# Output projection of an SSD mixer as 512x512 blocks, three of them inside the group iterations and five between the last group's scan steps

## The edit

The output projection's weights are cut into 8 blocks of 512 rows by 512 columns: block (p, half) takes the y of groups 2p and 2p+1 and gives one half of the columns. Blocks (0,0), (0,1) and (1,0) are computed in the iterations of groups 4, 5 and 6, after the third projection of each, into one of the three banks of the projections, and VectorE adds each to x at once. The other five stay behind the last iteration: (1,1) and (2,0) whole, (3,0) and (3,1) each in two parts, (2,1) whole between them. Their order in the stream and in the split buffers follows. The extra raw slots take other blocks, the order of splits on ScalarE and VectorE changes, the state outputs of the last group are moved from ahead of the addition to x to behind it, and the transposes of the new x for the first MLP use other banks.

```diff
-EXTRA = ((31,), (34, 43), (37, 46), (38, 47))
+EXTRA = ((31,), (36, 45), (39, 48), (40, 49))
+O_AT = {4: (0, 0), 5: (0, 1), 6: (1, 0)}
...
+    for g in range(GROUPS):
+        order += [("bc", g), ("x", g)] + ([("o", *O_AT[g])] if g in O_AT else []) + [("z", g)]
+    return order + [("o", 1, 1), ("o", 2, 0), ("o", 3, 0), ("o", 3, 1), ("o", 2, 1)]
...
+            def out_products(p, half, bank, k0, k1, start, stop):
+
+                b = o_block(p, half)
+                block_ready(b)
+                w = weights(b, 4)
+                for k in range(k0, k1):
+                    pe.wait_ge(ylo_done, 2 * p + k // 2 + 1)
+                    mm = three(ps[:, bank, :], [t[:, 4 * p + k, :] for t in (yT_hi, yT_lo)], [q[:, k, :] for q in w],
+                               start and k == k0, stop and k == k1 - 1)
+                if k1 == 4:
+                    mm.then_inc(o_done, 1)
+                return mm
...
+                    if i == 2 and g in O_AT:
+                        bank_free(pe, UNITS.index((g, "o")))
+                        out_products(*O_AT[g], unit_bank(g, "o"), 0, 4, True, True)
 
             pe.wait_ge(tap_done, 3 * (4 * GROUPS - 1))
+            out_products(1, 1, ACC + 1, 0, 4, True, False)
+            scan_4(GROUPS - 2)
+            scan_1(GROUPS - 1)
             pe.wait_ge(z_done, GROUPS)
-            w_out(0)
-            scan_1(GROUPS - 1)
-            scan_4(GROUPS - 2)
-            w_out(1)
+            out_products(2, 0, ACC, 0, 4, True, False)
             scan_2(GROUPS - 1)
-            w_out(2)
+            out_products(3, 0, ACC, 0, 2, False, False)
             scan_3(GROUPS - 1)
-            w_out(3)
-            w_out(4)
+            out_products(3, 1, ACC + 1, 0, 2, False, False)
             scan_4(GROUPS - 1)
-            w_out(5)
-            pe.wait_ge(ylo_done, GROUPS - 1)
-            accumulate_last(B_OUT + W_OUT - 2, (yT_hi, yT_lo), 2 * (W_OUT - 2), 0)
+            out_products(2, 1, ACC + 1, 0, 4, False, False)
+            out_products(3, 0, ACC, 2, 4, False, True)
+            out_products(3, 1, ACC + 1, 2, 3, False, False)
+            to_features(0, 0)
+            out_products(3, 1, ACC + 1, 3, 4, False, True)
...
ScalarE, behind the last iteration:
-            prepare(B_OUT + 3)
+            prepare(o_block(3, 0))
+            y_root(GROUPS - 2)
             scan_exps(GROUPS - 1)
-            prepare(B_OUT + 4)
-            y_root(GROUPS - 2)
-            prepare(B_OUT + 5)
             y_high(GROUPS - 2)
-            prepare(B_OUT + 6)
+            prepare(o_block(2, 1))
             y_squares(GROUPS - 1)
-            prepare(B_OUT + 7)
+            nc.scalar.activation(root[:, 15:16], eps[:, 0:1], ACT.Sqrt).then_inc(warmed, 1)
             y_root(GROUPS - 1)
+            prepare(B_MLP0)
             y_high(GROUPS - 1)
...
VectorE, inside the iterations (add_out is x += the block's bank):
-                prepare(3 * g + 3)
+                prepare_next()
+                if g in O_AT:
+                    add_out(g)
+                    prepare_next()
...
VectorE, behind the last iteration:
             scan_inputs(GROUPS - 1)
-            prepare(B_OUT + 3)
+            norm_y(GROUPS - 2)
             scan_decays(GROUPS - 1)
             add_earlier(GROUPS - 1)
-            norm_y(GROUPS - 2)
             y_low(GROUPS - 2)
+            prepare(o_block(3, 0))
             gate_y(GROUPS - 1)
-            prepare(B_OUT + 6)
+            prepare(o_block(3, 1))
             norm_y(GROUPS - 1)
+            prepare(o_block(2, 1))
             y_low(GROUPS - 1)
-            prepare(B_OUT + 7)
-            states(GROUPS - 1)
...
             add_products(0, B_MLP0 - 1)
+            states(GROUPS - 1)
             mlp(B_MLP0, 0, 0)
```

More of the change, by code:

```diff
@@ L53 @@
 AHEAD = 3
-EXTRA = ((31,), (34, 43), (37, 46), (38, 47))
+EXTRA = ((31,), (36, 45), (39, 48), (40, 49))
 W_IN = BUFS * GROUPS
-W_OUT = DI // (2 * P)
+W_OUT = 8
+O_AT = {4: (0, 0), 5: (0, 1), 6: (1, 0)}
 W_CM = CMW // 512
@@ L82, in raw_slot, with projection_order, release_order, o_block @@
     return n % RAWS, ring[n - RAWS] if n >= RAWS else None
-def split_buffer(b):
[L90 to L93, removed]
+def projection_order():
+    order = []
+    for g in range(GROUPS):
+        order += [("bc", g), ("x", g)] + ([("o", *O_AT[g])] if g in O_AT else []) + [("z", g)]
+    return order + [("o", 1, 1), ("o", 2, 0), ("o", 3, 0), ("o", 3, 1), ("o", 2, 1)]
+def release_order():
+    order = []
+    for g in range(GROUPS):
+        order += [("bc", g)] + ([("o", *O_AT[g])] if g in O_AT else []) + [("x", g), ("z", g)]
+    return order + [("o", 1, 1), ("o", 2, 0), ("o", 2, 1), ("o", 3, 0), ("o", 3, 1)]
+PROJ_ORDER = projection_order()
+PROJ_RELEASES = release_order()
+O_RELEASES = [what for what in PROJ_RELEASES if what[0] == "o"]
+SPARE = PROJ_ORDER.index(("o", 3, 1))
+def o_block(p, half):
+    return PROJ_ORDER.index(("o", p, half))
+def split_buffer(b):
+    if b < BUFS:
+        return b, None
+    if b == SPARE:
+        return BUFS, None
+    n = b - (BUFS if b < SPARE else BUFS + 1)
+    before = PROJ_ORDER.index(PROJ_RELEASES[n]) if n < B_MLP0 else n
+    return split_buffer(before)[0], before
 def mlp_order():
@@ L277, in program, with x_tile @@
         B_DECAY, B_BTR, B_XTR, B_Y = 3, 4, 5, 7
-        def x_tile(k):
-            return ps[:, TR + 2 * (k // 4) + k % 2, k % 4 // 2 * P:(k % 4 // 2 + 1) * P]
+        def x_tile(k, n):
+            first = (MIX, MIX + 1, B_DECAY, B_XTR) if n == 0 else (TR, TR + 1, MIX, MIX + 1)
+            return ps[:, first[2 * (k // 4) + k % 2], k % 4 // 2 * P:(k % 4 // 2 + 1) * P]
         def gelu_bank(kind, i):
@@ L308, in program @@
         unit_done, tap0_done, tap_done, silu_done = sem("unit_done"), sem("tap0_done"), sem("tap_done"), sem("silu_done")
+        o_done, o_added = sem("o_done"), sem("o_added")
         z_done, rows_kept = sem("z_done"), sem("rows_kept")
@@ L337, in program @@
         block = ctx.enter_context(nc.Block())
+        UNITS = []
+        for g in range(GROUPS):
+            UNITS += [(g, 0), (g, 1), (g, 2)] + ([(g, "o")] if g in O_AT else []) + [(g, 3), (g, 4)]
         def bank_free(engine, u):
@@ L343, in bank_free @@
                 return
-            g, i = divmod(u - 3, 5)
-            if i == 4:
+            g, i = UNITS[u - 3]
+            if i == "o":
+                engine.wait_ge(o_added, O_RELEASES.index(("o", *O_AT[g])) + 1)
+            elif i == 4:
                 engine.wait_ge(z_done, g + 1)
@@ L358, in used @@
                 return
-            if b < W_IN:
-                engine.wait_ge(unit_done, 5 * (b // 3) + (2, 4, 5)[b % 3])
+            if b >= B_MLP0:
+                engine.wait_ge(w_used, b - B_MLP0 + 1)
+                return
+            what = PROJ_ORDER[b]
+            if what[0] == "o":
+                engine.wait_ge(o_done, O_RELEASES.index(what) + 1)
             else:
-                engine.wait_ge(w_used, b - W_IN + 1)
+                engine.wait_ge(unit_done, 5 * what[1] + {"bc": 2, "x": 4, "z": 5}[what[0]])
         def high(b):
@@ L385, in unit_bank @@
         def unit_bank(g, i):
-            return (5 * g + i) % 3
+            return UNITS.index((g, i)) % 3
         OWN = (MAIN, 4, MAIN, MAIN)
@@ L491, in _ @@
             pool.dma_start(conv_out, conv_rows[:, :, :]).then_inc(conv_stored, 16)
+            make_low(B_MLP0 + 1)
             pool.wait_ge(st_add, GROUPS)
@@ L497, in bias_rows @@
             def bias_rows():
-                pool.wait_ge(w_used, W_OUT)
+                pool.wait_ge(o_done, W_OUT)
                 for i in range(2):
@@ L508, in bias_rows @@
                         pool.dma_start(b_parts[i].bitcast(F32)[row:row + 1, :], src[parts, :]).then_inc(b_placed, 16)
-            make_low(B_MLP0 + 1)
             for turns in EXTRA:
@@ L613, in project @@
             def project(g, i):
-                u, bank = 5 * g + i, unit_bank(g, i)
-                b = 3 * g + (0, 0, 1, 1, 2)[i]
+                u, bank = UNITS.index((g, i)), unit_bank(g, i)
+                b = PROJ_ORDER.index((("bc", "bc", "x", "x", "z")[i], g))
                 block_ready(b)
@@ L717, in accumulate_last @@
                         block_ready(b + j)
-                        if norm == 0 and j == 1:
-                            pe.wait_ge(ylo_done, GROUPS)
                         w = weights(b + j, 2)
@@ L734, in to_features @@
                 if n == 0:
-                    pe.wait_ge(st_add, GROUPS)
                     pe.wait_ge(yz_done, GROUPS)
+                    pe.wait_ge(cdec_done, GROUPS)
+                    pe.wait_ge(dec_done, GROUPS)
                 else:
@@ L740, in to_features @@
                     c0 = (4 * half + k) * P
-                    mm = pe.transpose(x_tile(4 * half + k), x[:, c0:c0 + P], ident[:, :])
+                    mm = pe.transpose(x_tile(4 * half + k, n), x[:, c0:c0 + P], ident[:, :])
                 mm.then_inc(hT_tr, 1)
-            def w_out(j):
```

(79 more changed lines are left out.)

## What the kernel has to compute

```
proj = h @ w_in                                # z, x, B, C, dt
y, h_final = ssd_scan(x, dt, A, B, C, h0)      # 8 groups, chunks of 128
y = y + xs * d_skip
y = y * silu(z)
y = rmsnorm of y inside each group, * norm_g
x = x + y @ w_out                              # 2048 -> 1024, the output projection
h2 = rmsnorm(x, g);  x = x + squared_relu_mlp(h2)
# then the second layer: gated MLP mixer, and a second squared-ReLU MLP
```

## The kernel as it stood

| | before |
|---|---|
| median of 3 runs | 551.5 us |
| the profiled execution | 551.29 us |
| its span, slowest core (4) | 549.6 us |
| spans of the 8 cores | 542.7 to 549.6 us |
| PE / DVE / ACT busy | 95% / 82% / 72% |
| DMA, mean over the span | 247 GB/s |
| chain that ended last | PE 56%, DMA 17%, ACT 12%, DVE 10% |
| PE line 531 in that chain | 43% |

### Profiler output for the unedited kernel

One profiled execution on the slowest core, in us unless ns is written; L12 is line 12 of the kernel. 1 busy time (PEld: TensorE's weight loads), 2 busy tenths in 40 slices (PEclk: granted clock), 3 DMA queues, 4 the chain that ended last, 5 costly groups with the idle time before them and its releaser, 6 DMA issues.

```text
span 549.6 us, 7204 instructions; the slowest of 8 cores (542.7 to 549.6 us)
## 1 busy us (share of the span) xinstructions
PE 521.6 (95%) x2700; PEld 434.1 (79%) x2700; DVE 449.0 (82%) x554; ACT 397.7 (72%) x453; POOL 56.5 (10%) x64
## 2 busy tenths in 40 slices
PE   3999899999999999998899999999999999989995
PEld 3789788888888888886678888887778777777774
DVE  2777899898989898988779888869798868877774
ACT  5667567575757676678398887879986799777772
POOL 1201201010101011110210050030000030000000
PEclk9999999999999999999999999999999999999998
DMA  8895334344344434649969999999999999999951
GB/s 201 318 343 199 147 116 154 119 150 125 143 126 144 138 131 141 204 170 308 333 205 320 354 335 334 346 342 339 345 333 326 348 350 341 341 337 336 339 179 38
DMA packets 21555, 136.00 MB, mean 247 GB/s; under 512 B 3040, under 2 KB 3824, under 8 KB 6160
## 3 DMA queue, kind: packets, MB, share of 16 engines
q1 hardware_dynamic: 19584, 129.53, 70.0%
q0 software_dynamic: 1936, 6.00, 3.4%
HBM read 132.69 MB, written 2.79 MB: 247 GB/s over the span
## 4 chain that ended last, share of the span: by engine, by line
PE 56%; DMA 17%; ACT 12%; DVE 10%; issue 3%; SPq 0%; ACTq 0%; DVEq 0%
PE ps L531 43%; DMA w_raw<-w_blocks 15%; ACT w_hi L921 6%; DVE w_lo L1182 5%; ACT h L921 2%; PE ps L665 2%; PE ps L628 2%; DMA x<-x_in 2%; DVE h L1182 2%; PE ps L656 1%; PE ps L684 1%; PE ps L687 1%; DVE h L1439 1%; PE ps L559 1%; PE ps L803 1%
## 5 line engine op out<-in xcount | busy, mean ns | idle before, releaser
L1182 DVE TENSOR_TENSOR w_lo<-w_raw,w_hi 128x2048 fp32r<-128x2048 f32 (+1 forms) x89 | 202.0, 2280 | 29.2 <-ACT w_hi L921 28.7
L531 PE MATMUL ps<-w_hi,h 128*128 128x512 f32 (+1 forms) x656 | 197.1, 374 | 5.8 <-DVE h L1439 5.5
L921 ACT ACTIVATE w_hi<-w_raw 128x2048 fp32r<-128x2048 f32 (+1 forms) x92 | 174.6, 1902 | 28.2 <-DMA w_raw<-w_blocks 25.5
L531 PEld LDWEIGHTS ps<-w_hi,h 128*128 128x128 f32 x656 | 119.6, 188 | 31.9 <-DVE h L1439 9.5
L531 PE MATMUL ps<-w_lo,h 128*128 128x512 f32 (+1 forms) x328 | 121.1, 369 | 0.0
L531 PE MATMUL ps<-h,w_hi 128*128 128x512 f32 x368 | 115.5, 395 | 0.0
L531 PEld LDWEIGHTS ps<-h,w_hi 128*128 128x128 f32 x368 | 68.0, 188 | 13.4
L531 PE MATMUL ps<-h,w_lo 128*128 128x512 f32 x184 | 71.7, 390 | 0.0
L531 PEld LDWEIGHTS ps<-w_lo,h 128*128 128x128 f32 x328 | 61.9, 189 | 9.6
L531 PE MATMUL ps<-h 128*128 128x512 f32 x264 | 66.6, 399 | 0.9 <-DVE h L1182 0.8
L1182 DVE TENSOR_TENSOR h<-w_raw,h 128x2048 fp32r<-128x2048 f32 x21 | 48.1, 2290 | 14.0 <-ACT h L921 14.0
(11 more groups left out here) (208 smaller groups left out, 659.0 us busy)
## 6 DMA issues: line engine op xcount, KB each, us to landing
w_raw<-w_blocks SPq DMA_DIRECT2D x112, 1024.0 KB, 15.3
arena<-w_blocks SPq DMA_DIRECT2D x7, 1024.0 KB, 9.6
arena<-hstate POOLq DMA_DIRECT2D x8, 256.0 KB, 3.1
st_out<-arena POOLq DMA_DIRECT2D x8, 256.0 KB, 3.0
arena<-x_in SPq DMA_DIRECT2D x3, 512.0 KB, 7.0
w_raw<-w_blocks SPq DMA_DIRECT2D x2, 512.0 KB, 12.0
arena<-vg POOLq DMA_DIRECT2D x1, 1024.0 KB, 18.6
x<-x_in SPq DMA_DIRECT2D x1, 512.0 KB, 9.2
```

The source lines that it names most:

```text
L531: mm = pe.matmul(out, left[a], right[b], start=first and n == 0, stop=last and n == 2)
L921: nc.scalar.activation(high(b)[:, cols], raw(b)[:, cols], ACT.Copy).then_inc(hi_done, 1)
L1182: nc.vector.tensor_tensor(low(b)[:, cols], raw(b)[:, cols], high(b)[:, cols].bitcast(F32), ALU.subtract).then_inc(lo_done, 1)
```

## Forecast, written ahead of the run

TensorE was taken to pace the iterations, and DMA the chain late in the kernel. Moved work cancelled out; 551.5 less 1 us (tail) less 2.5 us (stream) gave 548.0 us, range 543.5 to 551.8.

## Measured

Change in run time: +2.2%.

The kernel got slower: 563.5 us (median of 4 runs, 562.1 to 564.9) against 551.4 us, a ratio of 1.0217 with a 95% interval of 1.019 to 1.0244. That is 12 us.

The account below looks back on a forecast made before the run.

Parts of the forecast that it names:

- The iterations: Group iterations, TensorE setting the pace: three moved blocks of 2.73 us each lengthen them by about 8.2 us.
- The tail: After the last projections: 8.2 us less work, offsetting the iterations, plus 1 us gained from idle time and lost clock.
- The clock: Tail before, 250 to 270 us: granted clock 0.96 and 0.87, near 1.5 us lost, counted among what could be gained.
- The state outputs: Tail: moving them behind the addition to x takes 0.69 us for one operation out of the chain, counted as help.
- The stream: Weights' DMA late in the kernel: about 1 us head start plus part of the 280 to 300 us gap; 2.5 us gained.
- The strongest way to the other side: VectorE delays projections in iterations 4 to 6, or last group's chain lacks filler: at most 2 us an iteration, 554 us.

## Looking back

### Why the prediction was wrong

**What it said.** 548.0 us, 3.5 us less: three blocks moved into the iterations cost there what they save in the tail; 1 us comes from the tail's idle time and 2.5 us from the stream's head start. Measured: 563.5 us, 12 us more.

**The iterations: right.** It priced three blocks at 8.2 us. The last projections end at 246.9 us instead of 238.7, and in iterations 4 to 6 TensorE shows no gap: 10.00 us busy of every 10 at clock 1.00. With 33 of the 36 matmuls left out of them, the projections ended 7.9 us earlier and the ratio to the kernel before fell from 1.0217 to 1.0115.

**The tail: the step that failed.** The tail is the stretch from the end of the last projections to the first transposes of the new x. The three blocks were to lengthen the iterations by 8.2 us "and take as much from the tail; by work alone that is nought", with 1 us of idle time gained on top. That prices the tail as TensorE's work. The same prediction calls it a chain of the last group's scan steps with splits of blocks between them, and still gives the new order of the lists no price in the sum. The tail did not get 9.2 us shorter but went from 34.5 to 37.0 us. An estimate from the two traces: 8.2 us less of work, 6.5 us more of waits (TensorE idle 11.3 us instead of 4.8), and so some 4 us more for the lower clock. In this tail TensorE's work is not the limit: 8.2 us of dummy matmuls put into its waits made the changed kernel faster, 1.0094 instead of 1.0217 times the kernel before. With the three splits moved forward in VectorE's list the tail took 23.2 us, 11.3 us less than before the change: so it could get that much shorter, once the order of the lists allowed it.

**The main cause of the 12 us** is VectorE's order in the new tail. The low parts of the blocks (3,0), (3,1) and (2,1) are listed behind scan operations, and TensorE's list has scan steps 3 and 4 of the last group behind products of (3,0) and (3,1); the two lists wait for each other in turn, with TensorE idle 3.7, 3.4 and 4.3 us. With those three splits moved forward in VectorE's list, and nothing else, the kernel took 0.9982 of the time before (0.9958 to 1.0007) instead of 1.0217: 13 us back, more than the whole loss. With only the two scan steps moved ahead of the products in TensorE's list it took 1.0037. Cutting the circle on either side is enough for most of it.

**The clock: mis-sized as a term.** The prediction knew 1.5 us lost to the clock before and thought some of it a gain. After the longer gaps the granted clock between 260 and 280 us fell to 0.73 and 0.67 of full speed, where the lowest ten microseconds in the trace of before had 0.87, and 18 matmuls that take 4.41 us with the waits filled took 6.93 us. Some 5 us of the loss are of this kind: the tail of 37.0 us took 31.6 us with the dummy matmuls in its waits. They are a consequence of the waits: with the splits moved forward the clock stayed at 1.00 from 250 to 280 us on all eight cores, where in the changed kernel it was 0.50 to 0.81 on the eight cores between 270 and 280. Behind the last gap, matmuls of 512 columns start 0.42 to 0.43 us apart (1.2 GHz), and 0.23 us apart (2.4 GHz) once TensorE had worked from 276.2 to 281.5 us. The Trainium skill, "TensorE: Matmul & The Clock Gate", section "What's actually happening", says that the throttled state is the default and that activity releases the throttle. By that rule the slow matmuls belong behind the gaps, and the trace agrees.

**The state outputs: the wrong sign.** Moving the state outputs of the last group behind the addition to x was counted as a help, by the 0.69 us of one of their operations in the chain. Ahead of it VectorE waits 4.5 us for TensorE anyway; behind it they delay the squares and the first MLP's splits. The stretch from the transposes to the first MLP's steady pace (from where its matmuls follow one another almost without a gap) grew from 14.6 to 16.5 us, and moving them back gave 14.6 again. In the times this is within the noise: 1.018 (1.0152 to 1.0207) with them back, 1.0217 (1.019 to 1.0244) without.

**The stream: the term of 2.5 us did not arrive.** The stretch after the steady pace was 262.7 us instead of 261.8. The head start was there and was spent in the tail, as the busy time by stretch shows (last column GB/s; from the start to the last projections and from there to the steady pace, first of the kernel before, then of the changed one):

```profile
0.00:238.70 238.70, 228.20 (x1360) 197.56 (x1360) 196.46 (x364) 154.04 (x223) 30.45 (x44) 1.00 0.52 170
238.70:287.80 49.10, 43.95 (x215) 34.67 (x215) 39.91 (x47) 37.78 (x46) 8.00 (x6) 0.97 0.82 265
...
0.00:246.90 246.90, 235.81 (x1397) 203.62 (x1398) 204.75 (x370) 161.30 (x227) 30.47 (x44) 1.00 0.54 177
246.90:300.40 53.50, 39.82 (x180) 30.76 (x178) 33.14 (x44) 32.03 (x44) 7.35 (x6) 0.87 0.61 200
```

Rate times time is 43.7 MB instead of 40.6 when the projections end, 3.1 MB ahead, but 54.4 instead of 53.6 at the steady pace, 0.8 MB ahead. While splits wait, slots stay full. The stream does not hold the end in place whatever the tail does:

| kernel | steady pace against before | ratio, as us of 551.4 |
|---|---|---|
| changed | +12.6 | +12.0 |
| state outputs back | +10.4 | +9.9 |
| dummy matmuls in the waits | +7.1 | +5.2 |
| moved products left out | +5.9 | +6.3 |
| scan steps first in TensorE's list | +3.2 | +2.0 |
| splits first in VectorE's list | +1.7 | -1.0 |
| splits first, and state outputs back | -2.5 | -2.6 |

The middle column is the start of the steady pace on the slowest core of each trace less 287.8 us. Whatever moved it arrived at the end, to within 3 us; the widest miss, with the splits first, is of a core whose projections had ended 3 us late (its core 1 has -1.0). Which of the two then sets the pace, TensorE or the stream, stays open: from 350 to 540 us the changed kernel's stream ran at 340 GB/s with a DMA share of 0.99, that of before at 321 and 0.94, with TensorE busy 184 us of the 190 in both.

**The strongest way to the other side** named two things for 554 us: VectorE holding up the iterations, which did not happen, and the last group's chain left with too few products to fill its waits, which did. Its price of at most 6 us left out the scan steps waiting behind splits, and the clock.

The sum for the loss, from the two traces: 8.2 us in the iterations, 2.5 us of longer tail, 1.9 us for the state outputs, 0.9 us behind them, 13.5 us together, the difference of the two spans (563.1 less 549.6).

### What to carry to other kernels

Before work is moved out of a stretch, ask whether it is the stretch's limit or lies in its waits, and what the new order of the lists does to those waits. In the changed tail here 8.2 us of added matmuls cost nothing, so its length did not hang on TensorE's work; in the iterations the moved work took its full time, 8.2 us. The change paid, by 0.5% (0.9953), only once the order of splits in the tail had been mended too. Whether the kernel before would gain as much from earlier splits alone was not run, so the 0.5% is that of the whole and not of the moved blocks. When work is put between the steps of a chain, its inputs must be ready first: in an in-order list, a product that waits holds up the step behind it, so read the other engine's list for where that input is made. The Trainium skill, "Perfetto Trace Analysis", section "Optimization Strategy", says that interleaving regimes with different limits may help. Here the same interleaving of products and scan steps took 1.0217 times the kernel before with the low parts late, and 0.9982 with them early.

### What the runs showed of the hardware

More TensorE work made a kernel faster: 36 matmuls added to waits took the ratio from 1.0217 to 1.0094, with the granted clock of 260 to 280 us at 1.00 instead of 0.73 and 0.67. The clock did not come back with the first product behind a gap: in the changed kernel 18 matmuls followed one another from 276.2 us, and the first twelve took 5.3 us, to 281.5, before the next started at the closer distance:

```profile
281.08 0.63 PE L574 MATMUL ps<-w_hi,yT_lo 128*128 128x512 f32 x1
281.50 0.49 PE L574 MATMUL ps<-w_hi,yT_hi 128*128 128x512 f32 x1
281.83 0.40 PE L574 MATMUL ps<-w_lo,yT_hi 128*128 128x512 f32 x1
282.06 0.39 PE L574 MATMUL ps<-w_hi,yT_lo 128*128 128x512 f32 x1
```

That is the timeline of TensorE: the starts are 0.42 us apart, then 0.33, then 0.23.
